# Bank claims one by one, earlier evacuation, and half-width low-weight matmuls in a two-layer decoder trunk

## The edit

Three edits. The releases that a group of banks waits for are kept bank by bank, and TensorE claims each bank at the first matmul into it. ScalarE and VectorE copy state and values out of PSUM ahead of the last of four weight splits instead of behind it. In `linear_both` the low weights are multiplied by the high activations only, 132 columns instead of 264; in the last step the low weights go first, so that the matmul over all 264 columns closes the sum.

```diff
 def tiles(stage, read, aligned=False):
-            waits = {}
+            before[stage] = []
             for release in read:
                 b = place[0] % 8
-                if holder[b] is not None:
-                    s, n = holder[b]
-                    waits[s.name] = (s, max(n, waits.get(s.name, (s, 0))[1]))
+                before[stage].append(holder[b])
                 holder[b] = release
                 place[0] += 1
-            before[stage] = list(waits.values())
...
 ScalarE, each head h of layer 1 (VectorE has the same move for v and v_s):
-                split_to(W_V + 4 * (h + 1) + RING)
+                split_to(W_V + 4 * (h + 1) + RING - 1)
                 act.wait_ge(w_used, W_V + 4 * (h + 1))
                 for j in range(2):
                     act.copy(s0[h][:, j, :], bank(("v", h), j)).then_inc(s_kept, 1)
+                split_to(W_V + 4 * (h + 1) + RING)
...
-            def claim(stage):
+            def claim(stage, i=None):
-                for s, n in before[stage]:
+                released = {}
+                for held in before[stage] if i is None else before[stage][i:i + 1]:
+                    if held is not None:
+                        released[held[0].name] = (held[0], max(held[1], released.get(held[0].name, held)[1]))
+                for s, n in released.values():
                     pe.wait_ge(s, n)
...
 linear, linear_both (values has the same for its five banks):
-                claim(stage)
                 for k in range(count):
...
                     for m in range(MT):
+                        if k == 0:
+                            claim(stage, m)
...
 linear_both:
                         high, low = weight(w, k, slice(m * P, (m + 1) * P))
-                        pe.matmul(out, high, source(k), start=(k == 0), stop=False)
-                        mm = pe.matmul(out, low, source(k), start=False, stop=(k == count - 1))
+                        if k < count - 1:
+                            pe.matmul(out, high, source(k), start=(k == 0), stop=False)
+                            mm = pe.matmul(out[:, 0, :], low, source(k)[:, 0, :], start=False, stop=False)
+                        else:
+                            pe.matmul(out[:, 0, :], low, source(k)[:, 0, :], start=False, stop=False)
+                            mm = pe.matmul(out, high, source(k), start=False, stop=True)
```

More of the change, by code:

```diff
@@ L1363, in values @@
                         cols = slice(j * P, (j + 1) * P)
+                        if k == 0:
+                            claim(stage, j)
                         three(bank(stage, j), (g_hi[:, k, cols], g_lo[:, k, cols]), moving, k == 0, k == KD - 1)
                     for j, cols in enumerate((slice(A, B), slice(B, SMP))):
+                        if k == 0:
+                            claim(stage, 2 + j)
                         three(bank(stage, 2 + j), (hhi[:, k, cols], hlo[:, k, cols]), moving, k == 0, k == KD - 1)
+                    if k == 0:
+                        claim(stage, 4)
                     pe.matmul(bank(stage, 4)[0:SR, :], h_s[:, k, :], moving[0], start=(k == 0), stop=False)
```

## The program it belongs to

```python
for i in range(DEPTH):                      # DEPTH = 2
    hp, hs = rms_norm(xp, norm_mix[i]), rms_norm(xs, norm_mix[i])
    if i % 2 == 0:
        op, sp = retention(hp, s0, pos_p, ret_w_in[r], ret_w_out[r])
        os_, ss = retention(hs, state_ret[r], pos_s, ret_w_in[r], ret_w_out[r])
    else:
        op, k1, v1 = swa_prompt(hp, ...)
        os_, k2, v2 = swa_sample(hs, ..., cache_k, cache_v, ...)
    xp, xs = xp + op, xs + os_
    xp = xp + sq_relu_mlp(rms_norm(xp, norm_ffn[i]), ffn_w_up[i], ffn_w_down[i])
    xs = xs + sq_relu_mlp(rms_norm(xs, norm_ffn[i]), ffn_w_up[i], ffn_w_down[i])

def sq_relu_mlp(h, w_up, w_down):
    a = jax.nn.relu(h @ w_up)
    return (a * a) @ w_down
```

## Baseline

| | |
|---|---|
| time, median of 3 runs | 898.36 us (894.76 to 902.29) |
| time of the profiled execution | 896.24 us |
| its span on the slowest core | 894.5 us (884.3 to 894.5 over the cores) |
| TensorE busy | 840.3 us, 94% of the span, 5906 matmuls |
| VectorE, ScalarE, GpSimd busy | 516.3, 356.3, 102.9 us |
| HBM traffic of this core | 127.42 MB read, 5.26 MB written |
| chain that ended last | TensorE 72%, VectorE 11%, DMA 6%, issue 6% |

### Profiler output for the unedited kernel

How to read it: one execution, slowest core, us unless ns; L and a number is a source line. 1 busy time by engine, 2 the same in 40 slices (tenths; PEclk the granted TensorE clock), 3 DMA queues, 4 the chain that set the end, 5 groups by cost and what they waited for, 6 DMA issues and landing times.

```text
span 894.5 us, 13761 instructions; the slowest of 8 cores (884.3 to 894.5 us)
## 1 busy us (share of the span) xinstructions
PE 840.3 (94%) x5906; PEld 771.3 (86%) x5906; DVE 516.3 (58%) x576; ACT 356.3 (40%) x475; POOL 102.9 (12%) x99
## 2 busy tenths in 40 slices
PE   4999999999999999999999999999999478999897
PEld 4788997979787988878999999999998358999897
DVE  6876751222222656654667666545468858787654
ACT  3733522221212333224344444434343446666542
POOL 3000000000010001220003211100021101133000
PEclk9999999999999999999999999999999879999999
DMA  9804222020225534132565866665646116888783
GB/s 281 297 17 149 71 95 71 24 71 24 88 77 178 168 115 138 51 141 95 164 183 149 228 182 185 178 196 168 197 138 188 38 46 200 250 259 248 234 256 121
DMA packets 36557, 133.32 MB, mean 149 GB/s; under 512 B 4216, under 2 KB 4224, under 8 KB 36496
## 3 DMA queue, kind: packets, MB, share of 16 engines
q1 hardware_dynamic: 32976, 119.88, 44.1%
q0 software_dynamic: 3520, 12.56, 4.1%
HBM read 127.42 MB, written 5.26 MB: 148 GB/s over the span
## 4 chain that ended last, share of the span: by engine, by line
PE 72%; DVE 11%; DMA 6%; issue 6%; POOL 2%; ACT 2%; SPq 1%; POOLq 0%; DVEq 0%; ACTq 0%
PE ps L1234 19%; PE ps L1236 19%; PE ps L1235 19%; DMA wraw<-in_weights 4%; DVE wlo L806 3%; DMA xc_raw<-in_hist_xT 2%; PE ps L1416 2%; PE ps L1431 2%; DVE hid L821 2%; PE ps L1277 1%; PE ps L1278 1%; ACT whi L576 1%; POOL rl L498 1%; PE ps L1435 1%; PE ps L1369 1%
## 5 line engine op out<-in xcount | busy, mean ns | idle before, releaser
L806 DVE TENSOR_TENSOR wlo<-wraw,whi 128x1024 fp32r<-128x1024 f32 x212 | 261.3, 1251 | 232.3 <-ACT whi L576 231.8
L576 ACT CAST whi<-wraw 128x1024 fp32r<-128x1024 f32 x212 | 219.9, 1048 | 281.3 <-PE ps L1236 140.2
L1234 PE MATMUL ps<-hid,whi 128*128 128x260 f32 x544 | 156.8, 288 | 17.1 <-DVE hid L821 13.6
L1235 PE MATMUL ps<-hid,whi 128*128 128x260 f32 x544 | 154.0, 283 | 0.0
L1236 PE MATMUL ps<-hid,wlo 128*128 128x260 f32 x544 | 154.0, 283 | 0.0
L1234 PEld LDWEIGHTS ps<-hid,whi 128*128 128x128 f32 x544 | 103.3, 190 | 18.8 <-issue 14.6
L1235 PEld LDWEIGHTS ps<-hid,whi 128*128 128x128 f32 x544 | 103.7, 191 | 0.2
L1236 PEld LDWEIGHTS ps<-hid,wlo 128*128 128x128 f32 x544 | 103.3, 190 | 0.0
L1277 PE MATMUL ps<-hid,whi 128*128 128x264 f32 x320 | 79.5, 288 | 4.3 <-DVE wlo L806 2.6
L1278 PE MATMUL ps<-hid,wlo 128*128 128x264 f32 x320 | 78.7, 284 | 0.0
L1236 PE MATMUL ps<-ahi,wlo 128*128 128x260 f32 x256 | 72.3, 282 | 0.0
(11 more groups left out here) (263 smaller groups left out, 1631.9 us busy)
## 6 DMA issues: line engine op xcount, KB each, us to landing
wraw<-in_weights SPq DMA_DIRECT2D x212, 512.0 KB, 4.9
xc_raw<-in_hist_xT SPq DMA_DIRECT2D x6, 512.0 KB, 19.4
xstage<-in_hist_x SPq DMA_DIRECT2D x6, 512.0 KB, 19.0
xc_raw<-in_hist_x POOLq DMA_DIRECT2D x6, 512.0 KB, 3.5
ss<-in_state_in POOLq DMA_DIRECT2D x4, 512.0 KB, 6.4
out_state_p<-s POOLq DMA_DIRECT2D x4, 512.0 KB, 3.3
out_state_s<-ss POOLq DMA_DIRECT2D x4, 512.0 KB, 3.2
x<-in_xT SPq DMA_DIRECT2D x2, 520.0 KB, 8.9
```

The lines of the kernel that those rows point to most:

```text
L576: act.copy(whi[:, w % RING, :, :], wraw[:, w % RING, :, :]).then_inc(w_hi, 1)
L806: dve.tensor_tensor(wlo[:, w % RING, :, :], wraw[:, w % RING, :, :], f32(whi[:, w % RING, :, :]), ALU.subtract).then_inc(w_lo, 1)
L1234: pe.matmul(out, one[0], two[0], start=first, stop=False)
L1235: pe.matmul(out, one[0], two[1], start=False, stop=False)
```

## A guess before measuring

The prediction took weight loads, hardly TensorE, to bound layer 2's MLP: 64 tiles from about 2.1 to 1.9 us, some 10 us less, layer 1's bank edits at most 2, layer 2's attention nothing; 888 us, range 877 to 915.

## Timing with the edit

New time over old: 0.9948, so faster.

The changed kernel takes 892.39 us (889.47 to 894.59, median of 20 runs) against 896.98 us for the kernel before, run beside it. The ratio is 0.9948, with a 95% interval of 0.9928 to 0.9968: some 4.7 us, half a per cent. Some runs, of the kernel before up to 986.12 us, are longer at a lower granted clock on cores of one die; the ratios and intervals in this document leave them out.

A forecast was written before the change was run, and what follows sets the result against it.

The forecast's parts named there:

- The side: Whole kernel: faster, at 888 us; chances faster by over 1% 0.46, within 1% 0.29, slower by over 1% 0.25.
- the part that was to give at most 2 us: Layer 1: earlier freeing of state and value banks and bank-by-bank claims shorten no wait that ends last; together at most 2 us.
- the part that was to give 10: Layer 2's MLP: low-weight matmuls of 132 instead of 264 columns make its 64 tiles some 10 us shorter.
- The case that came: Whole kernel: a time within 1% of the kernel before, chance 0.29.
- the slope between 264 and 512 columns: Layer 2 matmuls: about 0.45 ns a column, so 132 columns take some 0.065 us.
- the main term: Layer 2: low-weight matmuls at 132 columns cut TensorE's weight tile from 1.95 to 1.5 us; MLP some 10 us less.
- this floor: Layer 2's narrow matmuls: a weight-load floor near the present 0.12 us would leave the time as it is.
- This rival: Layer 2's MLP and output projection: low matmuls cost 0.11 us more each, kernel near 950 us; slower by over 1%: 0.25.
- The sum: MLP and output projection: 576 low matmuls at 0.11 us more each end the kernel near 950 us.
- the tile then takes 1.9 us: Layer 2's MLP: its 64 tiles go from about 2.1 to 1.9 us, some 10 us less.
- loads bound the MLP: Layer 2's MLP: loads will not follow TensorE; with DMA at full share, 295 GB/s, a tile takes 1.8 us.
- layer 2's attention gives nothing: Layer 2's attention: held by VectorE, so the change gives nothing there.

## Afterwards

### Why the prediction came out as it did

The main cause of the gain is in layer 1: claiming banks one by one and copying states and values out of PSUM ahead of the next weight split took away two waits of TensorE, 3.0 us on every core. With these two edits alone the kernel measured 0.9964 of the kernel before (0.9949 to 0.9978); with the narrow matmuls alone, 1.0003 (0.9987 to 1.0019). The prediction had forecast 888 us, with 877 to 915 as the range, faster by some 10 us, nearly all of it from the narrow matmuls. The side was right and the time, 892.39 us, lies in the range, but by luck: the part that was to give at most 2 us gave 3.0, and the part that was to give 10 gave nothing that can be told from noise. The case that came, a change within 1%, had a chance of 0.29, less than the 0.46 of a larger gain.

- **That the bank edits shorten no wait that ends last, and give at most 2 us.** This missed, in mechanism and size. TensorE does run without gaps through the history sums and the values, as the prediction said, but the banks that the last head's values leave are the ones that the next stage wants. There the kernel before waited 1.7 us, at the query projection, for one bank of four, and 0.7 us at the output projection for a state update whose banks it needed last. Both stood in its list of waits. The prediction's list of waits began at 744 us, after layer 1.

- **That 132 columns cost 0.065 us, by the slope between 264 and 512 columns.** This is the step that failed for the main term. The slope is right where columns bound the matmul, but below 264 another bound takes over. In the changed kernel a high and a low matmul start every 0.235 us against 0.245 before, and with the low one cut to 66 columns still every 0.23. The narrow matmul does let the wide one behind it start after 0.06 us, as the slope has it, but the next narrow one starts only 0.17 us after that. Each matmul brings its 128x128 weights, and their loads follow each other at 0.11 to 0.13 us. The kernel before shows this price as well: in layer 1 four float32 matmuls of 4 columns take 0.51 us with such weights, and 0.25 with weights of 128x8. By halving columns a weight tile of 16 matmuls went from 1.96 to 1.88 us, not to 1.5. The prediction named this floor as a way in which the time stays as it was; it was the case that came. The Trainium skill, "TensorE: Matmul & The Clock Gate", section "LDWEIGHTS (loading the stationary operand)", puts a load at its columns over 1.2 GHz, 107 ns for 128. By that figure a tile of 16 would be an estimated 1.7 us. The step of 0.117 us at a granted clock of 1.00 agrees nearly; at 0.50 the runs show 0.217, and there the measurement decides.

- **That a narrow matmul may instead cost 0.11 us more, as a 128-column transposition takes 0.23.** This rival did not come: a high and a low matmul together take 0.235 us. Its price was read at 719 to 722.7 us, where the granted clock is 0.50 (kernel before, 720 to 721 us: busy us of PE, PEld, DVE, ACT and POOL with their instructions, granted clock, DMA share, GB/s):

```profile
720.00:721.00 1.00, 1.00 (x7) 1.00 (x6) 0.00 (x0) 0.00 (x1) 0.00 (x0) 0.50 0.00 0
```

At a clock of 1.00, in layer 1, transpositions of 128 columns start every 0.11 us. The sum was off too: 576 times 0.11 us are 63, which lead from 898 to some 960 and not to 950.

- **That the tile then takes 1.9 us, 10 us less in all.** From 2.1 to 1.9 us for 64 tiles would be 13 us; measured were 127.2 us for the MLP before and 125.2 after, with ranges that overlap. The 5 us that the floor leaves (1024 matmuls of the MLP, 0.005 us each) did not arrive. With the narrow matmuls alone the granted clock from 760 to 880 us fell to 0.96 in the mean of the cores, from 0.99 to 1.00. The traces record two levels, 1.00 and 0.50, so a mean of 0.96 is 8% of 120 us at half speed, an estimated 5 us lost. But the two cores that kept 0.98 and 0.99 took 125.5 and 126.1 us, no less than cores before (123.0 to 131.3). So the clock can account for the slower cores. That it took the 5 us is not shown, and the next point gives another reason.

- **That loads bound the MLP, at 1.8 us a tile with the DMA at full share.** That they follow no further was right, but the size was too low. With the low-weight matmuls left out altogether the MLP still took 125.2 us, 1.96 us a tile, the rate from 755 to 880 us was 239 to 244 GB/s, and the kernel gained 5.7 us over the bank edits alone. The low weights of a tile were still made every 2.06 us, against 2.04 before, so the tiles came no sooner. By the chain of waits the loads wait in the ring of four buffers (load 5 to 6.5 us, cast 1.06, subtraction 1.24, then the next load), and the DMA's share stayed at 0.75 to 0.85. No run with more buffers shows that the ring is the cause. As far as the run without the low-weight matmuls tells, the 10 us were out of reach for any narrowing of them.

- **That layer 2's attention gives nothing.** For this change it held: 96.4 us before and after. The reason given, that VectorE holds it, is only part of it: without the low-weight matmuls the stretch took 94.5 us, though no run shows what else holds it.

What the narrow matmuls add on top of the bank edits is 0.9948 against 0.9964, about 1.4 us, less than the two intervals can tell from nothing.

### What to carry to other kernels

Look at the list of waits of the bounding engine for single waits at the seams between stages, and ask for each buffer in a group who releases it: one late bank of four held a whole stage for 1.7 us, and claiming it at its first use, or having it copied out ahead of work that can wait, pays in full there. Before halving the columns of a matmul, measure the step from start to start at that width, since matmuls that bring their own weights have a floor (here 0.117 us each in the mean, nearly that of 264 columns). Before a price is taken from a row, read the granted clock there. And take the work away altogether once, to see what the change could give at best: here 5.7 us, with the clock as it was in that run.

### What the runs showed of the hardware

- Float32r matmuls that alternate between 264 and fewer columns, each with 128x128 weights of its own, take 0.233 us a pair, 0.117 each in the mean, at 132 columns as at 66, while the granted clock is 1.00. At 0.50 the pair takes 0.433 us, 0.217 each: the floor goes with the clock.
- The size of the weights sets the floor: at a clock of 1.00, four float32 matmuls of 4 columns took 0.25 us with weights of 128x8 and 0.51 us with weights of 128x128.
- In a pause of TensorE between the MLP's halves the clock could fall. With 132 columns in the low matmuls it was 0.54 over six microseconds on one core and 1.00 in the next window. In the one run with 66 columns it was 0.50 from 824 to 920 us on core 0 and from 768 to 972 us on core 5, through work almost without a gap, and the kernel took 981.9 us. That the number of columns is the cause is not shown. The Trainium skill, "TensorE: Matmul & The Clock Gate", section "What's actually happening", has two levels, 1.2 and 2.4 GHz, and the windows at 0.50 and 1.00 agree.
